# A convolution chunk projected between the queries, v between scores and probabilities, seven taps moved from TensorE to VectorE, and selection rounds in another order

### Which function is being tuned?

```python
proj = hn @ w_in                       # q (8 heads x 64), k, v (2 heads x 64), u (512 values + 512 gates)
attn_out = sliding_window_attention(q, k, v, attn_sinks, rel_bias)
conv_out = conformer_conv(u, ...)      # a * sigmoid(gate), 31 taps per channel, layer norm, silu, product
mixed = concatenate([attn_out, conv_out]) @ w_out
...
# second block, dsa_attention, for every block of 128 queries:
_, idx = lax.top_k(scores, n_sel)      # n_sel = 128
p = softmax(where(valid, q @ k_sel, -1e30)); out = p @ v_sel
```

### Which lines change?

In the mixer the third gate and value chunks are projected between queries 1 and 2, v and the fourth value chunk after the scores of blocks 0 and 1; v is turned after that. TensorE keeps 24 of the 31 taps of chunk 3, in three groups; the other seven go to VectorE at the end of its list of taps. `TAPS_PER_UNIT` goes from 5 to 6, so VectorE issues more taps per projected unit, and the order of its duties in attention is another. Other units have their low halves made by VectorE. ScalarE's copies of v and its diagonals move along. In sparse attention the same rounds of `select` are cut at other places: the value norms follow round 1 of block 2, the last round of block 2 comes after the logits of block 0, and the probabilities of block 2 come after round 11 of block 3.

```diff
         mixing("kk", QT, 0)
+        for c in range(2):
+            mixing("q", 0, c)
+        mixing("cg", gates_at, 2)
+        mixing("ca", values_at, 2)
+        for c in range(2, 4):
+            mixing("q", 0, c)
+        mixing("cg", gates_at, 3)
         mixing("v", QT + 1, 0)
-        for c in range(4):
-            mixing("q", 0, c)
-        for name, first in (("cg", gates_at), ("ca", values_at)):
-            for c in range(2, CC):
-                mixing(name, first, c)
+        mixing("ca", values_at, 3)
         def rows_unit(name, w, h, i):
...
         tap_diag = [tile[:, a, m * P:(m + 1) * P] for tile in (xn, cln) for a in range(2) for m in range(4)]
-        diags_plan = [3, 3, 3, 3, 4, 8, 7]
-        TAP_GROUPS = [(0, 8), (8, 16), (16, 24), (24, TAPS)]
+        diags_plan = [4, 4, 4, 4, 8]
+        TAP_GROUPS = [(0, 8), (8, 16), (16, 24)]
         brow = sc1[:, :, :, :].rearrange("p a h n -> p (a h n)")[0:NH, 0:SKEW]
...
         BESIDE_TAPS = [u for u in range(unit_at[("ca", CC - 1)] + 1)
-                       if u not in (unit_at[("q", 1)], unit_at[("q", 3)], unit_at[("cg", 3)], unit_at[("ca", 3)])]
-        TAPS_PER_UNIT = 5
+                       if u not in (unit_at[("cg", 2)], unit_at[("q", 2)], unit_at[("cg", 3)], unit_at[("ca", 3)])]
+        TAPS_PER_UNIT = 6
 
...
                 tile(("kk", 0), ("kk", 0))
-                tile(("v", 0), ("vT", 0))
-                for c in range(4):
-                    tile(("q", c), ("q", c))
-                    if c == 0:
-                        wait_read(pe, ("vT", 0))
-                        out = take("v", 0)
-                        for t in range(NT):
-                            mm = pe.transpose(out[:, t * P:(t + 1) * P], vT[:, t * P:(t + 1) * P], ident[:, :])
-                        full(mm, "v", 0)
-                for c in range(2, CC):
-                    tile(("cg", c), ("cg", c))
+                for key in (("q", 0), ("q", 1), ("cg", 2), ("ca", 2), ("q", 2), ("q", 3), ("cg", 3)):
+                    tile(key, key)
+
+            def turned_v():
+                wait_read(pe, ("vT", 0))
+                out = take("v", 0)
+                for t in range(NT):
+                    mm = pe.transpose(out[:, t * P:(t + 1) * P], vT[:, t * P:(t + 1) * P], ident[:, :])
+                full(mm, "v", 0)
 
...
                 if b == 0:
-                    for key in (("kk", 0), ("v", 0)) + tuple(("q", c) for c in range(4)):
+                    for key in (("kk", 0),) + tuple(("q", c) for c in range(4)):
                         wait_read(pe, key)
...
                 out = take("o", b)
+                if b == 0:
+                    wait_read(pe, ("v", 0))
                 for h in range(NH):
...
                 scores(1)
-                for c in range(2, CC):
-                    tile(("ca", c), ("ca", c))
-                for b in range(NT):
+                tile(("v", 0), ("vT", 0))
+                tile(("ca", 3), ("ca", 3))
+                turned_v()
+                probs_turned(0)
+                scores(2)
+                weighted_values(0)
+                probs_turned(1)
+                last_chunk_taps(0)
+                scores(3)
+                weighted_values(1)
+                for b in range(2, NT):
                     probs_turned(b)
-                    if b + 2 < NT:
-                        scores(b + 2)
-                        weighted_values(b)
-                        last_chunk_taps(b)
-                    else:
-                        last_chunk_taps(b)
-                        weighted_values(b)
+                    last_chunk_taps(b - 1)
+                    weighted_values(b)
 
...
                 for c in range(CC):
-                    if c < CC - 1:
-                        pe.wait_ge(s("conv_done"), c + 1)
-                    else:
-                        wait_read(pe, ("cv", NT - 1))
+                    pe.wait_ge(s("conv_done"), c + 1)
                     mm = pe.matmul(out[:, :], ones[:, :], cacc[:, c, :], start=c == 0, stop=c == CC - 1)
...
                 stream(u)
-                if u == unit_at[("q", 0)]:
+                if u == unit_at[("q", 1)]:
                     bias_spread()
-                if u == unit_at[("q", 2)]:
+                if u == unit_at[("ca", 2)]:
                     bias_back()
...
                 if u == unit_at[("wo", 0, 2)]:
-                    wait_full(sp, ("cv", NT - 1))
+                    wait_full(sp, ("cv", NT - 2))
                     sp.dma_start(gain_row, A["mix_post_row"].partition_broadcast(P)).then_inc(s("post_row_landed"), 16)
...
                 act.wait_ge(s("taps_landed"), 16)
-                for key, dst in [(("vT", 0), vT[:, :])] + [(("q", c), q1[:, c, :]) for c in range(4)]:
-                    cast_to(("v", 0) if key == ("vT", 0) else key)
-                    src = wait_full(act, key)
-                    act.activation(dst, src[:, :], ACT.Copy).then_inc(frees(key), 1)
+                def query(c):
+                    cast_to(("q", c))
+                    src = wait_full(act, ("q", c))
+                    act.activation(q1[:, c, :], src[:, :], ACT.Copy).then_inc(frees(("q", c)), 1)
                     last_chunk_diags()
-                    if key == ("q", 0):
-                        src = wait_full(act, ("v", 0))
-                        for t in range(NT):
-                            last = act.activation(v1[:, t, :], src[:, t * P:(t + 1) * P], ACT.Copy,
-                                                  scale=h_rec[:, t:t + 1])
-                        last.then_inc(frees(("v", 0)), 1)
-                for c in range(2, CC):
-                    cast_to(("cg", c))
-                    sigmoid(c)
+
+                query(0)
+                query(1)
+                cast_to(("cg", 2))
+                cast_to(("ca", 2))
+                sigmoid(2)
+                query(2)
+                query(3)
+                cast_to(("cg", 3))
+                sigmoid(3)
 
...
                         root_table()
-                    if b < 2:
-                        cast_to(("ca", 2 + b))
 
                 exps(0)
+                cast_to(("v", 0))
+                src = wait_full(act, ("vT", 0))
+                act.activation(vT[:, :], src[:, :], ACT.Copy).then_inc(frees(("vT", 0)), 1)
+                exps(1)
+                cast_to(("ca", 3))
+                src = wait_full(act, ("v", 0))
+                for t in range(NT):
+                    last = act.activation(v1[:, t, :], src[:, t * P:(t + 1) * P], ACT.Copy, scale=h_rec[:, t:t + 1])
+                last.then_inc(frees(("v", 0)), 1)
                 for b in range(NT):
-                    if b + 1 < NT:
+                    if 1 <= b < NT - 1:
                         exps(b + 1)
...
                                        ACT.Copy).then_inc(frees(("pT", b, i)), 1)
-                    if b < 2:
+                    if b == 1:
                         last_chunk_diags()
...
                     return
-                dve.wait_ge(s("dve_link"), before[lane])
+                if c == 3 and lane not in before:
+                    wait_read(dve, ("cv", NT - 2))
+                else:
+                    dve.wait_ge(s("dve_link"), before[lane])
                 done = dve.scalar_tensor_tensor(out=acc, in0=hpad[:, c, w:w + T], scalar=scale, in1=acc, op0=ALU.mult,
...
                 order += [(2, w) for w in range(TAPS)]
+                order += [(3, w) for w in range(TAP_GROUPS[-1][1], TAPS)]
                 left = iter(order)
...
                     some(TAPS_PER_UNIT if u in BESIDE_TAPS else TAPS_PER_UNIT + 2)
-                    if u >= 12:
-                        gate(u - 10)
+                    if u == unit_at[("cg", 2)] + 2:
+                        gate(2)
+                    if u == unit_at[("ca", 2)] + 2:
+                        value(2)
+                        gated(2)
+                gate(3)
                 return some
...
                 logits(0)
-                some(3)
+                some(2)
                 logits(1)
                 normalise(0)
-                value(2)
-                gated(2)
-                some(3)
                 value(3)
                 gated(3)
+                some(6)
+                normalise(1)
                 logits(2)
-                normalise(1)
-                some(5)
                 att_low(0)
+                some(4)
                 last_chunk(0)
+                normalise(2)
+                some(4)
                 logits(3)
-                normalise(2)
-                some(14)
                 att_low(1)
+                some(4)
                 last_chunk(1)
                 normalise(3)
+                att_low(2)
+                some(4)
+                last_chunk(2)
                 some(CC * TAPS)
-                last_chunk(2)
-                att_low(2)
-                last_chunk(3)
                 att_low(3)
...
                 head_norms()
-                select(2, 0, 3)
```

(10 more changed lines are left out.)

### Where does the old version spend its time?

The page is one execution under the profiler, slowest core; times in us unless marked ns, Lnnn a source line. Parts: engine busy times, 40 slices in busy tenths (PEclk is TensorE's granted clock), DMA queues, the critical chain, the costliest instruction groups (busy, mean ns, idle before and its releaser), DMA issues.

```text
span 2133.9 us, 28870 instructions
## 1 busy us (share of the span) xinstructions
PE 2107.8 (99%) x10536; PEld 1826.0 (86%) x10536; DVE 1444.5 (68%) x2711; ACT 853.1 (40%) x1295; POOL 1039.4 (49%) x574
## 2 busy tenths in 40 slices
PE   9999999999999999999999999999999999999999
PEld 7767888888777877899999999999998888888887
DVE  7973311110146995269998778787768889999997
ACT  5445422222253544343334444444433333333332
POOL 0304344444333433435467888888864346444441
PEclk9999999999999999999999999999999999999999
DMA  7202344444342222334447899998899999999996
GB/s 250 69 11 89 101 127 118 128 118 109 100 134 70 81 77 78 110 111 118 123 144 224 260 285 312 298 295 261 262 308 366 363 371 385 375 379 377 367 381 231
DMA packets 241656, 446.24 MB, mean 209 GB/s; under 512 B 102595, under 2 KB 152172, under 8 KB 241388
## 3 DMA queue, kind: packets, MB, share of 16 engines
q1 hardware_dynamic: 152992, 301.11, 42.5%
q0 software_dynamic: 55488, 134.83, 19.3%
q10 hardware_dynamic: 33036, 8.46, 1.8%
HBM read 401.38 MB, written 44.51 MB: 209 GB/s over the span
## 4 chain that ended last, share of the span: by engine, by line
PE 87%; DVE 5%; ACT 2%; DMA 1%; issue 0%; SPq 0%; DVEq 0%; ACTq 0%
PE bank L478 27%; PE bank L482 27%; PE bank L481 27%; PE bank L978 3%; PE bank L678 1%; DVE m L2100 1%; PE bank L950 1%; PE bank L666 1%; DVE xn L2101 1%; DMA wraw<-in_peer_u 1%; PE bank L887 0%; DVE isc L2101 0%; PE bank L872 0%; ACT sc L1357 0%; DVE vga L2138 0%
## 5 line engine op out<-in xcount | busy, mean ns | idle before, releaser
L1177 POOL TENSOR_TENSOR WL<-wraw,WH 128x1024 fp32r<-128x1024 f32 x172 | 439.0, 2555 | 704.0 <-ACT WH L1228 704.0
L1228 ACT ACTIVATE WH<-wraw 128x1024 fp32r<-128x1024 f32 x411 | 435.0, 1060 | 620.1 <-PE bank L478 403.5
L478 PE MATMUL bank<-XH,WH 128*128 128x384 f32 (+2 forms) x1840 | 662.9, 360 | 6.6 <-DVE XL L1760 3.6
L482 PE MATMUL bank<-XH,WL 128*128 128x384 f32 (+2 forms) x1840 | 652.0, 354 | 0.0
L481 PE MATMUL bank<-XL,WH 128*128 128x384 f32 (+2 forms) x1840 | 651.5, 354 | 0.0
L478 PEld LDWEIGHTS bank<-XH,WH 128*128 128x128 f32 x1840 | 345.6, 188 | 40.6 <-issue 5.4
L481 PEld LDWEIGHTS bank<-XL,WH 128*128 128x128 f32 x1840 | 345.7, 188 | 29.6 <-issue 1.0
L482 PEld LDWEIGHTS bank<-XH,WL 128*128 128x128 f32 x1840 | 345.3, 188 | 29.4
L2418 DVE TENSOR_TENSOR WL<-wraw,WH 128x1024 fp32r<-128x1024 f32 x239 | 292.1, 1223 | 87.2 <-ACT WH L1228 86.1
L478 PE MATMUL bank<-WH,GH 128*128 128x512 f32 x768 | 298.9, 389 | 0.0
L482 PE MATMUL bank<-WH,GL 128*128 128x512 f32 x768 | 298.8, 389 | 0.0
(11 more groups left out here) (324 smaller groups left out, 2552.7 us busy)
## 6 DMA issues: line engine op xcount, KB each, us to landing
wraw<-in_peer_u SPq DMA_DIRECT2D x128, 512.0 KB, 5.0
wraw<-in_peer_v SPq DMA_DIRECT2D x128, 512.0 KB, 7.4
activations<-ac SPq DMA_DIRECT2D x122, 192.0 KB, 3.7
ar<-activations SPq DMA_DIRECT2D x122, 192.0 KB, 4.8
gr<-gate_matrices SPq DMA_DIRECT2D x124, 128.0 KB, 6.2
wraw<-in_w_gate SPq DMA_DIRECT2D x22, 512.0 KB, 3.7
wraw<-in_w_up SPq DMA_DIRECT2D x22, 512.0 KB, 3.5
wraw<-in_w_down SPq DMA_DIRECT2D x22, 512.0 KB, 3.6
```

The costliest lines, as they stand in the source:

```text
L478: mm = pe.matmul(out, wh, xh, start=first, stop=False)
L482: return pe.matmul(out, wl, xh, start=False, stop=last)
L1177: pool.tensor_tensor(WL[:, u % NW, 0:m], wraw[:, u % NR, 0:m], WH[:, u % NW, 0:m].bitcast(F32), ALU.subtract).then_inc(s("w_lo"), 1)
L1228: act.activation(WH[:, u % NW, 0:k * n], wraw[:, u % NR, 0:k * n], ACT.Copy).then_inc(s("w_hi"), 1)
```

### How long did it take before?

| | |
|---|---|
| time, median of 3 runs | 2139.11 us (2136.86 to 2140.12) |
| the profiled execution | 2135.77 us, span 2133.9 us |
| TensorE (PE) busy | 2107.8 us (99%) |
| VectorE (DVE) busy | 1444.5 us (68%) |
| ScalarE (ACT) busy | 853.1 us (40%) |
| GpSimd (POOL) busy | 1039.4 us (49%) |
| TensorE clock granted, mean | 0.998 |

### What was expected?

TensorE, busy 99% of the span, was taken as the bound; 2 us from the mixer and 3.5 us from sparse attention sum to 5.5 us, from 2139.1 to 2133.6 us, range 2129 to 2139.5 us.

### Faster or slower?

Run time stayed within half a per cent, up by 0.39%.

| | before | after |
|---|---|---|
| time, median of 8 runs each | 2138.34 us (2134.75 to 2142.57) | 2145.41 us (2144.54 to 2150.54) |
| ratio to before, 95% interval | | 1.0039 (1.0030 to 1.0049) |
| the profiled execution / its span | 2135.77 / 2133.9 us | 2144.94 / 2143.2 us |
| TensorE / VectorE busy | 2107.8 / 1444.5 us | 2109.9 / 1454.6 us |

The change made the kernel slower: by 0.39% in the ratio, and by 7.1 us in the medians.

A forecast was written before the change was run, and what follows sets the result against it.

The forecast's parts named there:

- 2 from the mixer: Mixer: with seven taps leaving TensorE, it was put at 2 us shorter, with 0 to 6 as bounds.
- Sparse attention, 3.5 us gained: Sparse attention: TensorE's waits for block 2's probabilities (2.3 us) and value norms (1.5 us) nearly all go, 3.5 us gained.
- Both engines arrive together at the mean, so VectorE limits the gain: Mixer, mean over four chunks: VectorE's last addition ends at 148.9 us, the mean starts at 149.58; VectorE caps the gain.
- VectorE has 4.0 us more to do, and 4.2 us of idle time can take it: Mixer: seven more taps cost 4.7 us, one addition fewer returns 0.7; idle time before low halves during projections absorbs it.
- The rest of VectorE's waits for exponentials shrinks a little: Mixer: VectorE's remaining waits for exponentials shrink a little, as ScalarE's diagonals no longer hold up the blocks; no size given.
- The way to the other side: Mixer: late VectorE delays scores and low halves; 4 us of new waits outweigh the sparse part, about 2144 us; slower 0.10.

### Why was the prediction wrong?

The forecast was 2133.6 us, 5.5 us faster: 3.5 from the sparse attention and 2 from the mixer. Measured was 2145.41 us against 2138.34, ratio 1.0039 (1.0030 to 1.0049): slower.

The main cause lies in VectorE's list of work. Given ten more taps before attention, VectorE enters attention 9.2 us late (last gate product at 87.57 us instead of 78.39), and its list at the end of attention then puts it behind two waits of 6.20 and 4.80 us while eleven taps that wait for nobody stand behind them. Together they make the mixer 13.6 us longer in the profiled executions (its mean over the chunks ends at 166.9 us instead of 153.3), which outweighs the gain in sparse attention. Taking chunk 2's taps ahead of the two waits gave back 5.8 us by the medians (0.41% by the ratios to the kernel before), and five taps per unit instead of six another 6.2 us (0.28%); with both, the mixer's loss is gone.

- **Sparse attention, 3.5 us gained: right, if small.** With the selection rounds changed alone the kernel took 2132.46 us against 2137.25, ratio 0.9970 (0.9957 to 0.9983); 4.8 us by the medians. TensorE's waits of 2.3 and 1.5 us, and one of 0.9 us that was not named, shrank to 0.2.
- **Both engines arrive together at the mean, so VectorE limits the gain: right, and stronger than said.** With five taps per unit again and the rest of chunk 2's taps taken ahead of the two waits, TensorE finished attention at 144.3 us instead of the 149.6 of the kernel before, and then waited 3.25 us for the last seven taps; the mean ended at 152.5 us instead of 153.3. The kernel took 2133.39 us, no better than the selection rounds alone (2132.46).
- **VectorE has 4.0 us more to do, and 4.2 us of idle time can take it: this is the step that failed.** The sum took seven taps for the load, but the stretch in which the idle time lies got ten taps more (6.7 us) and the products of chunk 2 (1.4 us), 8.1 us against 4.2. It took each tap at its undisturbed 0.67 us: from 40 to 88 us of the kernel after the 50 taps had a mean of 857 ns against a median of 740, single taps being up to 2.1 us longer, and one low half 1.6 us, beside GpSimd's low halves. And the idle time was not free: in the kernel before two of GpSimd's low halves, begun while taps ran, ended at 57.5 and 68.8 us, about where the two idle times of VectorE (55.2 to 57.4 and 66.6 to 68.6 us) ended. With GpSimd's low halves cut to 8 of 1024 columns and all the extra work left, the mean tap was 749 ns, the gate product came at 80.61 us instead of 87.57, and the kernel took 2140.40 us instead of 2145.41. With ten taps fewer ahead of attention and the better order, the gate product came at 79.08 us and the kernel took 2133.39 us; with the better order alone it took 2139.60.
- **The rest of VectorE's waits for exponentials shrinks a little: right, and beside the point.** Its wait for the sums of exponentials fell from 2.7 to 0.4 us. Behind it came the new waits of 6.20 and 4.80 us.
- **The order at the end had no term in the sum.** VectorE's work was counted by its amount alone. The diff moves the low half of block 2 and the third group's addition ahead of the last taps. VectorE takes its list in order, so each wait for another engine also holds back the taps of chunk 2 behind it, which wait for nobody. With eleven taps of chunk 2 taken first, and nothing else changed, the kernel took 2139.60 us instead of 2145.41.
- **The way to the other side was named, but too small.** It said that a late VectorE would add 4 us of waits, at about 2144 us and a chance of 0.10. The mechanism was right: from the first scores to the mean's end TensorE waited 17.4 us instead of 4.5, so the size was far too small. That 2144 is near the measured time is luck: by the prediction's own figures 4 us of waits against 3.5 us gained make 2139.6 us, not 2144.

Part of TensorE's loss is its clock, for which the prediction had no term. The granted clock in three stretches from 79 us on (third figure from the right, as a share of full speed), in the kernel before:

```profile
79.00:95.00 16.00, 15.16 (x77) 1.00 0.22 66
95.00:150.00 55.00, 51.35 (x243) 0.94 0.07 20
150.00:170.00 20.00, 19.87 (x73) 1.00 0.09 27
```

And after, with TensorE waiting in each of them:

```profile
core 0: us, PE busy (x), PEclk, DMA share, GB/s
79.00:95.00 16.00, 13.56 (x56) 0.89 0.07 27
95.00:150.00 55.00, 45.23 (x217) 0.88 0.07 20
150.00:170.00 20.00, 14.77 (x60) 0.83 0.07 26
```

So part of each stretch ran at 1.2 instead of 2.4 GHz. One set of 32 products of probabilities and v, right behind a wait of 3.24 us, took 6.15 us at a granted clock of 0.51, where the next set took 3.33. From the first scores to the mean's end TensorE was busy 72.7 us instead of 72.2, although 6.2 us of taps had left it and only 0.7 us (the turning of v) had come in; so about 6 us of the 13.6, an estimate, are products that ran slower. The waits cost more than their own length.

What stays open: why GpSimd's low halves held VectorE up more in the kernel after than before. The four units stand at the same places in the order, and the rows suggest that the idle time they had used was filled with taps; but no run varied only the moment at which the two meet. Nor does any run tell the moved taps from the new places of the third chunk and v among the projections; with both repairs in VectorE's list the two together cost nothing that shows.

### What carries over to other kernels?

Moving work from a full engine to one with idle time needs that idle time in the stretch where the work lands; count the load per stretch, with the work that the change moves in along with it, and not over the whole stage. In the list of an engine that works in order, put work that waits for nobody ahead of work that waits for another engine, above all near the end of a stage. And where an engine's instructions are slowed by another engine running beside it, take their cost from rows in which both run.

### What did the runs show of the hardware?

GpSimd's low half and VectorE's instructions on operands in SBUF get in each other's way, and which of the two pays varies. GpSimd's timeline of the kernel before, where VectorE's taps went on at their usual pace from 47 to 55 and from 58 to 67 us:

```profile
52.57 4.92 POOL L1177 TENSOR_TENSOR WL<-wraw,WH 128x1024 fp32r<-128x1024 f32 x1 [10.15 <-ACT WH L1228]
62.89 5.95 POOL L1177 TENSOR_TENSOR WL<-wraw,WH 128x1024 fp32r<-128x1024 f32 x1 [5.40 <-ACT WH L1228]
75.53 5.18 POOL L1177 TENSOR_TENSOR WL<-wraw,WH 128x1024 fp32r<-128x1024 f32 x1 [6.69 <-ACT WH L1228]
86.49 2.40 POOL L1177 TENSOR_TENSOR WL<-wraw,WH 128x1024 fp32r<-128x1024 f32 x1 [5.78 <-ACT WH L1228]
```

And of the kernel after:

```profile
51.52 8.57 POOL L1180 TENSOR_TENSOR WL<-wraw,WH 128x1024 fp32r<-128x1024 f32 x1 [9.28 <-ACT WH L1231]
61.94 2.81 POOL L1180 TENSOR_TENSOR WL<-wraw,WH 128x1024 fp32r<-128x1024 f32 x1 [1.85 <-ACT WH L1231]
74.22 3.14 POOL L1180 TENSOR_TENSOR WL<-wraw,WH 128x1024 fp32r<-128x1024 f32 x1 [9.47 <-ACT WH L1231]
```

Four of these stretched from some 2.4 to between 4.9 and 8.6 us: there GpSimd paid, and the taps beside them kept their pace. Each of the four ended 2.3 us after VectorE's run of taps had stopped, about the length of an undisturbed one. Before, the runs stopped at 55.2 and 66.6 us for idle time and at 78.4 us for a gate product, which reads one operand from a bank; after, at 57.8 us for a gate product, and VectorE's next low half took 2.81 us instead of 1.22. The other two of the kernel after took 2.8 and 3.1 us: there VectorE paid, with taps of up to 2.88 us instead of 0.74. Why those two got in between VectorE's instructions and the four did not is not shown. The spans of GpSimd are rough, so the lengths on VectorE and the run with GpSimd kept quiet are the evidence.

The Trainium skill, page "SBUF — State Buffer", section "SBUF: two separate sides", says that VectorE and GpSimd share one pair of ports under an exclusive lock, and that of a VectorE instruction with two inputs in SBUF and a GpSimd instruction that reads SBUF the one that starts first holds it for its whole length, while "the other fully blocks". The traces here agree: single taps were lengthened by 2.1 us (2.88 less 0.74), near the 2.4 us of a whole GpSimd instruction, and the lengthening went away (no tap over 0.754 us) when GpSimd's instructions were cut short.
